# Expert tokens fetched and given back by indexed DMAs through device memory

### What is the reference?

```python
def moe_swiglu(x, router, w_gate, w_up, w_down):
    B, S, D = x.shape
    xt = x.reshape(B * S, D)
    logits = (xt @ router).astype(jnp.float32)
    top_v, top_i = lax.top_k(logits, TOP_K)          # TOP_K = 2 of N_EXPERTS = 8
    gates = jax.nn.softmax(top_v, axis=-1)
    combine = jnp.sum(jax.nn.one_hot(top_i, N_EXPERTS, dtype=jnp.float32) * gates[..., None], axis=1)
    y = jnp.zeros((B * S, D), jnp.float32)
    for e in range(N_EXPERTS):
        y = y + combine[:, e:e + 1] * swiglu(xt, w_gate[e], w_up[e], w_down[e]).astype(jnp.float32)
    return y.astype(x.dtype).reshape(B, S, D)
...
x = layer_norm(DN_ALPHA * x + ffn, ln_ffn_g[i], ln_ffn_b[i])
```

### What does the change do?

`ye_hi`, `ye_lo`, `y_acc` and `pickT` go. GpSimd stores x to device memory (`x_rows`). For every expert, ahead of all of them, TensorE multiplies the one-hot matrix with two columns of numbers, which gives for each slot the row of x and the row of `y_rows` (token, plus 256 where the expert is the token's second). GpSimd fetches the rows with an indexed DMA into `x_slots`, while the expert before runs; TensorE transposes them (eight 128 x 128 per tile), ScalarE and VectorE split them. Results are written by one copy to `ye`, and go to `y_rows` by an indexed DMA. Slots without a token have a row number beyond the bound, and are not moved. After the last expert both halves of `y_rows` are read back, and VectorE adds each, times its gate, to ALPHA * X. In a one-tile expert, the transposes of the last block's h come earlier (between the two down panels of the block before), with their result in the other half of `hT`. Ahead of the first expert, TensorE also does 20 transposes of the identity.

```diff
-        ye_hi = sb("ye_hi", [P, TT, D], f32r)
-        ye_lo = sb("ye_lo", [P, TT, D], f32r)
...
+        ye = sb("ye", [P, TT, D])
+        x_slots = sb("x_slots", [P, TT, D])
+        router_x = sb("router_x", [P, KT, T])
+        pick = sb("pick", [P, 2, TT, T])
...
+        x_rows = nc.dram_tensor("x_rows", (T, D), fp32)
+        y_rows = nc.dram_tensor("y_rows", (2 * T, D), fp32)
+        parts = [t[:, :, :].rearrange("p k t -> p (k t)").bitcast(fp32).rearrange("p (t d) -> p t d", t=TT)
+                 for t in (xT_hi, xT_lo)]
...
+            sp.wait_ge(ye_out, 16 * TT * EXPERTS)
+            for tt in range(TT):
+                for k in range(2):
+                    at = k * T + tt * P
+                    sp.dma_start(parts[k][:, tt, :], y_rows[at:at + P, :]).then_inc(y_in[tt], 16)
...
-            nc.gpsimd.tensor_scalar(y_acc[:, :, :], X[:, :, :], ALPHA, None, ALU.mult).then_inc(y_added, 1)
+            for tt in range(TT):
+                pool.wait_ge(x_ready, 10 + 2 * tt)
+                pool.dma_start(x_rows[tt * P:tt * P + P, :], X[:, tt, :]).then_inc(x_rows_out, 16)
+
+            def fetch(e):
+
+                at = min(e, EXPERTS - 1)
+                pool.wait_ge(row_ready, at + 1)
+                if e:
+                    pool.wait_ge(panel_used, N_MOE + 1 + (e - 1) * PER_FFN)
+                for st in range(TT):
+                    pool.indirect_dma_start(x_slots[:, st, :], None, x_rows[:, :],
+                                            bass.IndirectOffsetOnAxis(row_at[:, at, st, 0:1], 0),
+                                            bounds_check=T - 1, oob_is_err=False).then_inc(rows_in, 16)
+
+            def give_back(e):
+
+                pool.wait_ge(ye_ready, e + 2)
+                for st in range(TT):
+                    pool.indirect_dma_start(y_rows[:, :],
+                                            bass.IndirectOffsetOnAxis(row_at[:, e, st, 1:2], 0), ye[:, st, :], None,
+                                            bounds_check=2 * T - 1, oob_is_err=False).then_inc(ye_out, 16)
+
+            pool.wait_ge(rows_zero, 1)
+            pool.wait_ge(x_rows_out, 16 * TT)
+            fetch(0)
+            for e in range(EXPERTS):
+                fetch(e + 1)
+                if e:
+                    pool.wait_ge(ye_out, 16 * TT * e)
+                nc.gpsimd.memset(table_end[:, 1:2], 0.0).then_inc(ye_free, 1)
+                give_back(e)
...
+                if nt == 1:
+                    round_hT(FB - 1)
+                copy_gathered(e + 1)
+                if nt == 2:
+                    round_hT(FB - 1)
                 panel("down", FB - 1, 1)
-                if e is not None:
-
...
+                round_panel(first + PER_FFN, e)
+                round_panel(first + PER_FFN + 1, e)
+                act.wait_ge(panel_used, number(first + PER_FFN, e))
+                act.wait_ge(ye_free, e + 1)
+                nc.scalar.activation(ye[:, 0:nt, :].rearrange("p s (k n) -> p (s k) n", k=2),
+                                     psum[:, 4:4 + 2 * nt, :], ACT.Copy).then_inc(ye_ready, 1)
...
-            act.wait_ge(x_ready, 12)
-            nc.scalar.activation(xT_hi[:, :, :].rearrange("p k t -> p (k t)"), X[:, :, :].rearrange("p t d -> p (t d)"),
-                                 ACT.Copy).then_inc(x_hi_ready, 1)
             act.wait_ge(gate_arg_ready, 1)
             nc.scalar.activation(gate_exp[:, :], gate_arg[:, :], ACT.Exp).then_inc(gate_exp_ready, 1)
-            act.wait_ge(moe_zero, 3)
-            for i in range(4):
-                copy_gathered(0, i)
+            act.wait_ge(xT_psum, 16)
+            act.wait_ge(x_rows_out, 16 * TT)
+            nc.scalar.activation(X[:, :, :], X[:, :, :], ACT.Copy, scale=ALPHA).then_inc(x_alpha, 1)
+            act.wait_ge(moe_zero, 1)
+            copy_gathered(0)
...
-            def copy_gathered(turn, i):
-
-                dve.wait_ge(xg_psum, turn * 4 + (i + 1))
-                nc.vector.tensor_copy(xg_lo[:, 2 * i:2 * i + 2, :].rearrange("p k t -> p (k t)"),
-                                      bank(gather_bank(turn, i) + 1)).then_inc(xg_lo_ready, 1)
+                rest_panel(first + PER_FFN, e)
+                rest_panel(first + PER_FFN + 1, e)
+
+            def rest_gathered(turn):
+
+                for b in range(2):
+                    dve.wait_ge(xg_hi_ready, turn * 2 + (b + 1))
+                    nc.vector.tensor_tensor(xg_lo[:, 4 * b:4 * b + 4, 0:P],
+                                            bank(b).rearrange("p (k t) -> p k t", k=4),
+                                            xg_hi[:, 4 * b:4 * b + 4, 0:P].bitcast(fp32),
+                                            ALU.subtract).then_inc(xg_lo_ready, 1)
 
             def one_hot(e):
 
+                if e >= 2:
+                    dve.wait_ge(row_psum, e - 1)
                 for tt in range(TT):
-                    last = nc.vector.tensor_scalar(pick[:, tt, :], consts[:, C_IOTA:C_IOTA + T], slot[:, tt, e], None,
-                                                   ALU.is_equal)
+                    last = nc.vector.tensor_scalar(pick[:, e % 2, tt, :], consts[:, C_IOTA:C_IOTA + T],
+                                                   slot[:, tt, e:e + 1], None, ALU.is_equal)
                 last.then_inc(pick_ready, 1)
 
-            def add_scattered(e, tt):
-
...
+            def row_numbers(e):
+
+                dve.wait_ge(row_psum, e + 1)
+                nc.vector.tensor_scalar(row_at[:, e, :, :].rearrange("p s k -> p (s k)"),
+                                        bank(6 + e % 2, 0, 4), float(NO_ROW), None, ALU.add).then_inc(row_ready, 1)
...
+            def combined(tt, k):
+
+                if k:
+                    return
+                if tt == 0:
+                    dve.wait_ge(x_alpha, 1)
+                dve.wait_ge(y_in[tt], 32)
+                for i in range(2):
+                    for half in range(2):
+                        s = slice(512 * half, 512 * half + 512)
+                        if i:
+                            dve.wait_ge(dve_done, steps[0] - 1)
+                        nc.vector.scalar_tensor_tensor(X[:, tt, s], parts[i][:, tt, s], gates[:, tt, i:i + 1],
+                                                       X[:, tt, s], ALU.mult, ALU.add).then_inc(dve_done, 1)
+                        steps[0] += 1
+                dve.wait_ge(dve_done, steps[0])
+
+            layer_norm(3, lambda tt, k: X[:, tt, 512 * k:512 * k + 512], None, combined)
...
-                    if e is not None and j == 1:
-                        pe.wait_ge(y_added, e * 4 + 3)
...
+                def transpose_h(j):
+
                     pe.wait_ge(h_ready, q(j) + 1)
                     for tt in range(nt):
                         for kk in range(4):
                             last = nc.tensor.transpose(bank(ub[tt], kk * P, kk * P + P), h[:, tt, kk * P:kk * P + P],
                                                        ident)
                     last.then_inc(hT_psum, 1)
+
+                if e is not None and nt == 2:
+                    transpose_rows(1, 2)[1].then_inc(xg2_psum, 1)
+                for j in range(FB):
+                    last_block = e is not None and j == FB - 1
+                    if e is not None or j:
+                        pe.wait_ge(silu_done, q(j))
+                    for half in range(2):
+                        n0 = first + FFN_AT["gate", j, half]
+                        if e is None and j == 0:
+                            wait_xT(1, half)
+                        elif e is not None and j == 0:
+                            pe.wait_ge(xg_lo_ready, e * 2 + (half + 1))
+                            if nt == 2 and half == 0:
+                                pe.wait_ge(lo_ready, number(n0 + 1, e))
+                                for kk in range(4):
+                                    three_passes(bank(0), lhs(kk, 0), panel(n0, 512 * kk, 512 * kk + 512),
+                                                 kk == 0, False)
+                                pe.wait_ge(xg_lo_ready, e * 2 + 2)
+                                pe.wait_ge(xg2_lo_ready, e + 1)
+                                for kk in range(4):
+                                    last = three_passes(bank(1), lhs(kk, 1), panel(n0, 512 * kk, 512 * kk + 512),
+                                                        kk == 0, False)
+                                last.then_inc(panel_used, 1)
+                                continue
+                        wide_panel(n0, e, half, gb, lhs, e is not None and j == 0 and half == 0)
+                    if e is not None or j:
+                        pe.wait_ge(hT_lo_ready, q(j))
+                    for half in range(2):
+                        wide_panel(first + FFN_AT["up", j, half], e, half, ub, lhs)
+                    if e is not None and j == 1:
+                        pe.wait_ge(ye_ready, e + 1)
+                    if j:
...
+                    if j:
```

(149 more changed lines are left out.)

156 lines of the change are left out of this document (42 added, 114 removed).

### What does the profiler show before the change?

How to read it: one execution, slowest core, us unless ns; L and a number is a source line. 1 busy time by engine, 2 the same in 40 slices (tenths; PEclk the granted TensorE clock), 3 DMA queues, 4 the chain that set the end, 5 groups by cost and what they waited for, 6 DMA issues and landing times.

```text
span 1782.6 us, 21358 instructions
## 1 busy us (share of the span) xinstructions
PE 1650.4 (93%) x7593; PEld 1340.3 (75%) x7594; DVE 1263.7 (71%) x1018; ACT 981.1 (55%) x836; POOL 98.2 (6%) x110
## 2 busy tenths in 40 slices
PE   6789999987976999999997998999999999999996
PEld 5567888877865887888886786887887787787784
DVE  4774444468966887444445985987987987987987
ACT  3634334332833676334334775676676776776773
POOL 0110000036402000000000000000000000000000
PEclk9999999989978999999998999999999999999999
DMA  9245555543032998455544996898997997997991
GB/s 287 83 135 196 194 176 189 190 141 119 1 102 84 331 360 303 167 187 188 178 153 149 364 366 248 329 363 303 327 372 289 342 369 278 355 370 267 364 366 67
DMA packets 180729, 430.07 MB, mean 241 GB/s; under 512 B 6873, under 2 KB 7057, under 8 KB 180672
## 3 DMA queue, kind: packets, MB, share of 16 engines
q1 hardware_dynamic: 179136, 424.34, 66.8%
q0 software_dynamic: 1536, 4.91, 0.9%
HBM read 428.17 MB, written 1.05 MB: 241 GB/s over the span
## 4 chain that ended last, share of the span: by engine, by line
PE 77%; DVE 13%; issue 5%; ACT 3%; DVEq 1%; DMA 1%; ACTq 0%; POOL 0%; SPq 0%
PE psum L1022 25%; PE psum L1023 24%; PE psum L1024 24%; DVE w_lo L642 5%; ACT w_hi L438 2%; PE psum L1250 2%; PE psum L1222 1%; DVE y_acc L843 1%; DVE cv L898 1%; DVE hT_lo L778 1%; DMA raw<-in_attn_w_qkv_dram 1%; DVE probs L688 1%; DVE row_max L693 1%; DVE stats L738 0%; DVE cv L874 0%
## 5 line engine op out<-in xcount | busy, mean ns | idle before, releaser
L642 DVE TENSOR_TENSOR w_lo<-raw,w_hi 128x2048 fp32r<-128x2048 f32 x402 | 921.1, 2300 | 327.5 <-ACT w_hi L438 325.3
L438 ACT ACTIVATE w_hi<-raw 128x2048 fp32r<-128x2048 f32 x402 | 768.0, 1914 | 319.1 <-PE psum L1024 313.1
L1022 PE MATMUL psum<-w_hi,xg_hi 128*128 128x512 f32 x1008 | 406.8, 404 | 23.6 <-DVE w_lo L642 12.0
L1023 PE MATMUL psum<-w_lo,xg_hi 128*128 128x512 f32 x1008 | 399.8, 397 | 0.0
L1024 PE MATMUL psum<-w_hi,xg_lo 128*128 128x512 f32 x1008 | 399.7, 397 | 0.0
L1022 PE MATMUL psum<-w_hi,hT_hi 128*128 128x512 f32 x616 | 245.0, 398 | 13.1 <-DVE hT_lo L778 13.1
L1022 PEld LDWEIGHTS psum<-w_hi,xg_hi 128*128 128x128 f32 x1008 | 190.3, 189 | 73.0 <-DVE w_lo L642 17.5
L1023 PE MATMUL psum<-w_lo,hT_hi 128*128 128x512 f32 x616 | 243.9, 396 | 0.0
L1024 PE MATMUL psum<-w_hi,hT_lo 128*128 128x512 f32 x616 | 243.7, 396 | 0.0
L1024 PEld LDWEIGHTS psum<-w_hi,xg_lo 128*128 128x128 f32 x1008 | 190.1, 189 | 46.5
L1023 PEld LDWEIGHTS psum<-w_lo,xg_hi 128*128 128x128 f32 x1008 | 190.5, 189 | 43.0
(11 more groups left out here) (187 smaller groups left out, 1339.0 us busy)
## 6 DMA issues: line engine op xcount, KB each, us to landing
raw<-in_moe_w_gate_dram SPq DMA_DIRECT2D x114, 1024.0 KB, 5.2
raw<-in_moe_w_up_dram SPq DMA_DIRECT2D x112, 1024.0 KB, 5.4
raw<-in_moe_w_down_dram SPq DMA_DIRECT2D x112, 1024.0 KB, 5.1
raw<-in_ffn_w_gate_dram SPq DMA_DIRECT2D x14, 1024.0 KB, 5.1
raw<-in_ffn_w_up_dram SPq DMA_DIRECT2D x14, 1024.0 KB, 5.1
raw<-in_ffn_w_down_dram SPq DMA_DIRECT2D x14, 1024.0 KB, 4.7
raw<-in_conv_pw_w_dram SPq DMA_DIRECT2D x12, 1024.0 KB, 5.0
raw<-in_attn_w_qkv_dram SPq DMA_DIRECT2D x6, 1024.0 KB, 15.8
```

The costliest lines, as they stand in the source:

```text
L438: nc.scalar.activation(w_hi[:, n0 % SPLIT, :], raw[:, n0 % RAW, :], ACT.Copy).then_inc(hi_ready, 1)
L642: nc.vector.tensor_tensor(w_lo[:, n0 % SPLIT, :], raw[:, n0 % RAW, :], w_hi[:, n0 % SPLIT, :].bitcast(fp32), ALU.subtract).then_inc(lo_rea ...
L1022: nc.tensor.matmul(o, st[0], mv[0], start=start, stop=False)
L1023: nc.tensor.matmul(o, st[0], mv[1], start=False, stop=False)
```

### How long did it take before?

| what | before |
|---|---|
| time of the profiled execution | 1784.53 us |
| its span | 1782.6 us |
| mean granted TensorE clock | 0.972 |
| TensorE busy, share of the span | 1650.4 us, 93% |
| VectorE / ScalarE / GpSimd busy | 1263.7 / 981.1 / 98.2 us |
| DMA moved, mean rate | 430.07 MB, 241 GB/s |
| share of TensorE in the chain that ended last | 77% |
| last x of the layer before, first expert matmul (chain) | 543.1 us, 570.6 us |
| in between, split of x into high and low part (chain) | 1.80 us, 2.29 us |
| matmuls over gathered tokens, of each pass | 1008 = 112 x 9 tiles |

### What did the forecast say?

The prediction took TensorE to bound the expert stage, with DMA close behind. From 1787 us it took 44 us gained in the experts and added 12 us at the two ends, giving 1755 us, range 1738 to 1776.

### Did it help?

Run time went down by 1.4%.

The changed kernel took 1762.4 us (median of 4 runs, 1757.95 to 1766.49) against 1787.22: a ratio of 0.9858, with a 95% interval of 0.9825 to 0.9891, about 25 us less. Its runs fell in two pairs, at 1766 us with a mean granted clock of 0.956 and at 1758 us with 0.962; the profiled execution (1766.22 us, span 1764.4 us) is of the upper pair. Between the two profiles the mean clock went from 0.972 to 0.956, TensorE from 1650.4 to 1616.0 us busy, VectorE from 1263.7 to 1218.6.

The account below looks back on a forecast made before the run.

Parts of the forecast that it names:

- TensorE bounds the stage, 7 us less work per expert: One-tile experts: TensorE the bound, DMA close behind; gather, scatter and one-hot transposes leave, row transposes come, 7 us less work.
- The scatter had filled a gap; 1 to 2 us more idle time: Second block's start: without the scatter, TensorE idles 1 to 2 us more while VectorE makes h and the first panel.
- An expert of 125 to 127 us, eight times 5.5, 44 us gained: Expert loop: each expert takes 125 to 127 us instead of 132.3; eight times about 5.5 us gives 44 us gained.
- the way to the slow side: Expert loop: row transfers delay weight loads, TensorE waits 7 us or more per expert, loses full clock; about 1800 us; 0.08 slower.
- DMA stays below the bound: Expert loop: about 1 MB more per expert; 45 MB at 371 GB/s take 121.5 us, below the expected 125 to 127.
- 3 us more at the start: Before the first expert: x's split and first gather go, a store, row numbers and a fetch come; 3 us more.
- 9 us more at the end: After the last expert: rows stored, then read back, two trips against one scatter; 9 us more.

### Why was the prediction right, and where its terms were not?

The kernel got faster by 25 us (1787.22 to 1762.4); 1755 was forecast, with 1738 to 1776. The main cause is the one that was named, work taken out of the expert loop: a one-tile expert took 132.3 us before and takes 126.0 after where the clock is full, within the 125 to 127 forecast. But the reason has two halves, and the prediction knew only one. Where TensorE is never idle, its work counts in full: 3.5 us of transposes of the identity, put into the changed kernel there, made an expert 3.5 us longer (129.5 us) and the kernel 17.3 us slower. There the gather (four pieces of 0.96 us) became eight transposes of 0.87 us in all, 3.0 us less. Behind the expert boundary TensorE and VectorE were full together: with scatter and gather cut short the kernel before gained 2.8 us, with VectorE's gated adds cut short 2.5, with both 10.1. The change takes away both, the adds (four of 0.7 us) along with the scatter, and so it gained 1.4 us there. From the last matmul of the first block to the first one over hT in the second block it was 16.30 us before and is 14.86 after (TensorE's timeline, first the kernel before, then the changed one):

```profile
1510.95 0.39 PE L1024 MATMUL psum<-w_hi,xg_lo 128*128 128x512 f32 x1
...
1527.25 0.40 PE L1022 MATMUL psum<-w_hi,hT_hi 128*128 128x512 f32 x1
...
1494.39 0.40 PE L1072 MATMUL psum<-w_hi,xg_lo 128*128 128x512 f32 x1
...
1509.25 0.40 PE L1070 MATMUL psum<-w_hi,hT_hi 128*128 128x512 f32 x1
```

In this stretch 3.66 us of scatter and 0.36 of transposes of the one-hot matrix went, and waits of 0.97 and 1.55 us came.

Point by point:

- *TensorE bounds the stage, 7 us less work per expert.* Right for the middle. At the boundary it was an equal bound of two engines, hidden by the way busy TensorE looks (129.17 of 132 us).
- *The scatter had filled a gap; 1 to 2 us more idle time.* Right in kind, and under-sized for that gap: TensorE now waits 0.97 us for h and 1.55 us for the panel behind it, 2.5 us. What made up for it was not in the sum: with the last block's h transposed earlier, a wait of 1.32 us for hT ahead of the last down panels is gone. In all, TensorE's waits in a one-tile expert went from 2.75 to 3.78 us, 1.0 more: the foot of the forecast, met by luck. From start to start, the last block gave 5.1 of the 6.3 us (3.0 by the gather, 1.3 by this wait, the rest by shorter ones), the second block 1.4, and the first took 0.2. That the earlier transposes took the wait away is read from the profiles; no run changes them alone.
- *An expert of 125 to 127 us, eight times 5.5, 44 us gained.* This step failed in size: 35.8 us came in the profile. Missing was the clock. It was named only as part of the way to the slow side, and came without any late weight load, as these waits end with VectorE's work: at the waits of 0.97 and 1.54 us the granted clock fell to 0.61 and 0.53 in two stretches of 4 us, its lower level of 1.2 GHz for a part of them, and a matmul took 0.43 in place of 0.23 us. The two-tile expert, with 1.60 and 1.11 us of waits at the same place and the same slow matmuls behind them, even became 3 us longer (254.6 us); with the row transfers taken out of the loop the clock stayed full at this place, and it took 250.3. The Trainium skill, TensorE: Matmul & The Clock Gate, section "HAM oscillation — how this bites in real kernels", tells of a kernel in which longer waits, for DMA, between groups of matmuls brought the lower clock back at every turn of its loop. This trace agrees in part: shorter waits were enough, but only four of the seven one-tile experts lost clock at them. With the gaps filled by transposes of the identity the kernel took 1753.53 us, 8.9 less, at a clock of 1.00 from 976 to 1726 us. So the clock took back about 9 us.
- *The 44 us once more.* With these 9 the experts give about 45, but that they meet the 44 is in part luck. The fourth expert began, in the kernel before, with a wait of TensorE of 6.63 us for which the profile names nothing, and in the changed one with one of 2.61 us. That expert gave 9.5 us (139.7 to 130.2), about 3 more than the 6.3 of a plain one, and no sum had them. Why this wait stands there, and why it shrank, is open. The first matmul behind it, in the kernel before and in the changed one:

```profile
1100.55 0.79 PE L1022 MATMUL psum<-w_hi,xg_hi 128*128 128x512 f32 x1 [6.63 <-issue]
...
1098.16 0.79 PE L1070 MATMUL psum<-w_hi,xg_hi 128*128 128x512 f32 x1 [2.61 <-issue]
```

- *DMA stays below the bound.* Right: 365 GB/s in the middle, a share of 0.97 over an expert, and without the row transfers in the loop the kernel took 1757.56 us, 4.8 us less by the medians of runs that overlap, with an expert of 126.0 us at full clock in both.
- *3 us more at the start.* It was 7.7. The row numbers were named without a price: for all eight experts they are 13.79 us of matmuls of two columns, which stand ahead of the first expert although the loop needs seven of the eight sets later. With two sets in place of eight the start was 9.3 us shorter. Another 3.64 us in the path, the transposes of the identity, were not in the sum.
- *9 us more at the end.* It was 8.3: 1.02 us to issue and 2.10 to land the last store, 4.52 to read back, against a scatter of 3.92.

Sum of the profile: -35.8 + 7.7 + 8.3 + 1.6 (the stretch ahead of the experts, which the change hardly touches) = -18.2 us of span. By the medians it is 25 us: the profiled execution of the kernel before was 2.7 us under its median, and that of the changed kernel, one of the two with more clock lost, 3.8 us over.

### What carries over to other kernels?

Count the work taken away from each engine at the place where it stood: where two engines are nearly full side by side, relieving one gives little (2.8 or 2.5 us here), and a change pays that relieves both (10.1 us). Work that is removed between two dependent steps leaves an idle gap, and on TensorE the gap can cost more than its length, since the matmuls behind it may run at half clock; a few transposes of the identity there can be worth more than they cost. Set-up for all turns of a loop, placed ahead of the first, stands in the path in full.

### What did the runs show that was not expected?

- Fewer instructions made the kernel slower. With 12 of 16 matmuls of each scatter left out the kernel before took 1861.81 us, and with half of each gather left out 1837.89, against 1788.33; the changed kernel with fewer matmuls ahead of the loop took 1799.04. All three moved 89 packets of instructions (1.46 MB) where the others moved 43 or 44 (0.70 to 0.72 MB), and TensorE waited some 8 to 12 us at the start of most experts with nothing to wait for in the profile. The kernel with the same number of matmuls, cut to 8 columns, had 44 packets and one such wait of 6.5 us, which the kernel before has too. The Trainium skill, Runtime: NRT & Kernel Launch, section "Instruction fetch mechanics", says that instructions come in blocks of 16 KiB and that a taken branch to a block that isn't loaded forces a fetch; 0.70 MB in 43 packets are 16.3 KB each, which agrees. That the blocks of the loop fell otherwise is inferred from this, it isn't in the rows.
- A matmul over 8 columns took 0.11 us, half of one over 512 (0.23 us), with its 128 x 128 weights loaded each time.
- The four runs of the changed kernel lie at two times, 1758 and 1766 us, with mean clocks of 0.962 and 0.956. Only one at 1766 us has a profile, so where the other two kept more clock is not shown. With the gaps filled the four runs lay between 1751.39 and 1756.17 us.
